# V projection issued at the end of the scan, and another order of weight loads

**Trace summary.** One profiled execution on the slowest core, in us unless ns is written; L12 is line 12 of the kernel. 1 busy time (PEld: TensorE's weight loads), 2 busy tenths in 40 slices (PEclk: granted clock), 3 DMA queues, 4 the chain that ended last, 5 costly groups with the idle time before them and its releaser, 6 DMA issues.

```text
span 675.8 us, 11376 instructions; the slowest of 8 cores (663.4 to 675.8 us)
## 1 busy us (share of the span) xinstructions
PE 484.3 (72%) x4264; PEld 248.5 (37%) x4264; DVE 320.2 (47%) x366; ACT 307.5 (46%) x410; POOL 182.7 (27%) x128
## 2 busy tenths in 40 slices
PE   1887736669385923236999299959889897929994
PEld 0111224224132411012555144426667575713441
DVE  4211243271777678516666100015858777632432
ACT  3323570126677676620332124346757676613332
POOL 1000000000232223222666300002625443443665
PEclk9988955679688977767999699988969698979998
DMA  7999548000000360000000621730000000005886
GB/s 195 308 299 311 175 125 123 1 1 0 0 1 0 38 88 1 0 0 0 1 1 1 87 39 54 195 125 2 3 3 2 3 2 3 3 3 171 295 304 225
DMA packets 18711, 53.88 MB, mean 80 GB/s; under 512 B 1377, under 2 KB 9697, under 8 KB 17505
## 3 DMA queue, kind: packets, MB, share of 16 engines
q1 hardware_dynamic: 11378, 44.77, 20.2%
q0 software_dynamic: 7280, 8.39, 9.5%
HBM read 51.06 MB, written 10.49 MB: 91 GB/s over the span
## 4 chain that ended last, share of the span: by engine, by line
PE 58%; DVE 15%; ACT 9%; DMA 9%; issue 6%; POOL 1%; POOLq 0%; DVEq 0%; ACTq 0%; SPq 0%
PE ps L828 9%; PE ps L607 8%; PE ps L435 6%; PE ps L715 5%; PE ps L764 5%; DMA big<-w_ada 5%; PE ps L643 4%; PE ps L426 4%; DVE big L478 4%; PE ps L336 4%; PE ps L769 4%; PE ps L484 4%; ACT big L719 2%; DVE big L727 2%; DMA big<-w_in 2%
## 5 line engine op out<-in xcount | busy, mean ns | idle before, releaser
L727 DVE TENSOR_TENSOR big<-big 128x1024 bf16<-128x1024 bf16 x76 | 82.9, 1122 | 93.5 <-ACT big L719 93.1
L719 ACT ACTIVATE big<-ps 128x1024 bf16<-128x1024 f32 x76 | 74.8, 1019 | 19.7 <-PE ps L715 12.7
L484 PE MATMUL ps<-big 128*128 128x512 f32 x64 | 42.8, 830 | 49.4 <-DVE big L478 49.4
L764 PE MATMUL ps<-big 128*64 128x32 bf16 (+1 forms) x984 | 68.3, 243 | 6.5 <-DMA big<-vscr 4.2
L607 PE MATMUL ps<-big 128*128 128x512 bf16 x256 | 61.7, 386 | 13.4 <-DVE big L578 13.4
L769 PE MATMUL ps<-big 128*64 128x32 bf16 (+3 forms) x800 | 68.5, 259 | 0.0
L336 PE MATMUL ps<-big 128*1 128x512 f32 x96 | 48.2, 657 | 25.6 <-ACT big L310 15.2
L780 POOL TENSOR_TENSOR big<-big 128x512 f32<-128x512 f32 x16 | 23.3, 1456 | 157.4 <-ACT big L719 87.3
L435 PE MATMUL ps<-big 128*128 128x512 bf16 x256 | 59.0, 391 | 8.8 <-POOL big L418 8.8
L828 PE MATMUL ps<-big 128*128 128x512 bf16 x256 | 58.3, 386 | 5.8 <-DVE big L802 4.4
L715 PE MATMUL ps<-big 64*128 64x32 bf16 (+1 forms) x984 | 52.2, 252 | 8.7 <-ACT big L719 7.0
(11 more groups left out here) (118 smaller groups left out, 681.6 us busy)
## 6 DMA issues: line engine op xcount, KB each, us to landing
big<-x SPq DMA_DIRECT2D x32, 512.0 KB, 6.3
big<-w_ada SPq DMA_DIRECT2D x8, 1536.0 KB, 18.0
out<-big SPq DMA_DIRECT2D x16, 512.0 KB, 4.2
big<-w_in POOLq DMA_DIRECT2D x6, 1024.0 KB, 13.7
big<-vscr SPq DMA_DIRECT2D x2, 2048.0 KB, 9.1
big<-w_out POOLq DMA_DIRECT2D x1, 2048.0 KB, 17.1
vscr<-big SPq DMA_DIRECT2D x1, 2048.0 KB, 11.0
big<-wbd SPq DMA_DIRECT2D x1, 512.0 KB, 4.8
```

The source lines that it names most:

```text
L484: OP("tensor", (lambda e, g=g, q=q, b=b: e.matmul(bank(b), lhsT=wbd[:, g * 4 + cj, :], rhs=XC[:, q * 512:(q + 1) * 512], start=True, stop= ...
L719: OP("scalar", (lambda e: e.activation(out=Pt[pt][0:Pn], in_=sview, func=AF.Exp, scale=0.125)), reads=[("pb", sb_), ("pb", sb_ + 1)], writ ...
L727: OP("vector", (lambda e: e.tensor_tensor(out=pv, in0=pv, in1=mview, op=ALU.mult)), reads=[("P", pt), "maskT"], writes=[("P", pt)])
L764: OP("tensor", (lambda e, of=of, lh=lh, rh=rh, st=first[a][0]: e.matmul(of, lhsT=lh, rhs=rh, start=st, stop=False, skip_group_check=True)) ...
```

**Old kernel.**

- time, median of 2 runs: 677.84 us (676.44 to 679.24)
- the profiled execution: 677.74 us; span of the slowest core 675.8 us
- busy, share of the span: PE 72%, PEld 37%, DVE 47%, ACT 46%, POOL 27%
- chain that ended last: PE 58%, DVE 15%, ACT 9%, DMA 9%, issue 6%

**Computes.**

```python
h = rms_norm(x, norm_pre) * (1.0 + scale) + shift          # scale, shift, gate from c @ w_ada
xa, ga, q, k, v, gb = jnp.split(h @ w_in, SPLIT_IDX, -1)   # six groups of 512 columns
xa = causal_depthwise_conv(xa, conv_w, conv_b)
ya = rg_lru(xa, ...) * silu(ga)                            # gates, then a scan along the sequence
ya = rms_norm(ya, norm_rec)
qh, kh = rotary(heads(q)), rotary(heads(k)); vh = heads(v) # 8 heads of 64
outs, lses = zip(*[dilated_attention(qh, kh, vh, w, d)     # (128,1), (512,4), (2048,16)
                   for (w, d) in DILATED_PATTERNS])
yb = rms_norm(combine(outs, lses) * silu(gb), norm_att)
x = x + gate * rms_norm(concat(ya, yb) @ w_out, norm_post) # S = 2048, D = 1024
```

**Change tried.** The V projection is taken out from between q/k and gb and cut into four batches of four blocks, through banks 4 to 7, which are issued in the last passes of the scan loop and behind it; `V1` is put where the two `XA` buffers lie, and its evictions wait for a snapshot of all engines' last operations, taken when the last convolution that reads the buffer has been issued. The weight slots are refilled in another order: V and K during the scan, Q after the fence, gb behind q/k; K is projected before Q. The store of V to DRAM and the load of `V2` are issued at the start of the q/k stage.

```diff
+        def v_mm(batch):
+            for q in range(4):
+                blk = 4 * batch + q
+                b = 4 + q
+                for kc in range(8):
+                    OP("tensor", (lambda e, kc=kc, b=b, blk=blk: e.matmul(bank(b), lhsT=hT[:, kc, blk * 128:(blk + 1) * 128],
+                                                                           rhs=Wsl[0][:, kc, :], start=(kc == 0), stop=(kc == 7))),
+                       reads=[("W", 0), ("hT", blk)], writes=[("pb", b)])
+
+        def v_evac(batch, dep):
+            for q in range(4):
+                blk = 4 * batch + q
+                b = 4 + q
+                OP("scalar", (lambda e, blk=blk, b=b: e.activation(out=V1[:, blk].rearrange("p h m -> p (h m)"), in_=bank(b), func=AF.Copy)),
+                   reads=[("pb", b)], writes=[("V", blk)], extra=dep)
...
                 if cjn == 3:
-                    load_w(2 + t % 2, t % 2)
+                    load_w(4 if t % 2 == 0 else 3, t % 2)
...
             if t < 8:
                 rec_act(t, ev)
+            if t in (7, 8):
+                v_evac(t - 7, xa_dead[0])
             if t + 1 < 8:
                 rec_conv0(t + 1)
                 rec_conv(t + 1)
+                if t + 1 == 5:
+                    xa_dead[0] = p.snapshot()
+                if t + 1 == 7:
+                    xa_dead[1] = p.snapshot()
+            if t in (6, 7, 8):
+                v_mm(t - 6)
             if t >= 1:
                 rec_s2c(t - 1)
+        v_evac(2, xa_dead[1])
+        v_mm(3)
+        v_evac(3, xa_dead[1])
...
+        load_w(2, 0)
+        OP("sync", lambda e: e.dma_start(out=vscr_d.rearrange("(b p) e -> p b e", p=128), in_=V1.rearrange("p b h m -> p b (h m)")),
+           reads=[("V", b) for b in range(NB)], writes=["vscr"], dma_sem="vs0")
+        OP("sync", lambda e: e.dma_start(out=V2.rearrange("p (n r) h m -> p n (r h m)", n=4),
+                                         in_=vscr_d.rearrange("(n i r) e -> i n (r e)", n=4, r=4)),
+           reads=["vscr"], writes=["V2"], dma_sem="vs1")
...
-            s, blk = i // NB, i % NB
+            s, blk = 1 - i // NB, i % NB
...
         pipeline(2 * NB, [(0, qk_a), (2, qk_c)])
-        load_w(4, 0)
         load_w(5, 1)
-        for blk in range(NB):
...
```

More of the change, by code:

```diff
@@ L36, in op, with snapshot @@
         return i
-    def fence(self, engs, keys=None):
+    def snapshot(self):
         last = {}
@@ L43, in fence @@
             last[("d", o["dma_sem"]) if o["dma_sem"] else ("e", o["eng"])] = i
-        dep = set(last.values())
+        return set(last.values())
+    def fence(self, engs, keys=None, dep=None):
+        if dep is None:
+            dep = self.snapshot()
         for e in engs:
@@ L542, in rec_s2c @@
                reads=[("yT", cj)], writes=[("SQall", cj)])
+        V1 = b16v(RA, NB * 512).rearrange("p (b h m) -> p b h m", b=NB, h=8)
+        def v_mm(batch):
[12 more added lines that the diff above has]
+                   reads=[("pb", b)], writes=[("V", blk)], extra=dep)
+        xa_dead = {}
         inproj_mm(0, 0)
@@ L584, in build_program @@
         cur[0] = RA
+        o_V = alloc(NB * 512 // 2)
+        assert o_V == RA
+        o_KT = alloc(4 * S // 2)
         o_QT = alloc(4 * S // 2)
-        o_KT = alloc(4 * S // 2)
-        o_V = alloc(NB * 512 // 2)
         o_V2 = alloc(NB * 512 // 2)
@@ L592, in build_program @@
         KT = b16v(o_KT, 4 * S).rearrange("p (j t) -> p j t", j=4)
-        V1 = b16v(o_V, NB * 512).rearrange("p (b h m) -> p b h m", b=NB, h=8)
         V2 = b16v(o_V2, NB * 512).rearrange("p (b h m) -> p b h m", b=NB, h=8)
```

**Effect.** Faster: a run takes 2.7% less time than it did.

The changed kernel takes 658.82 us (median of 11 runs), the kernel before 678.71 us (10 runs); the ratio is 0.973, 95% interval 0.968 to 0.977, about 18.5 us less. The medians take in some slower executions of both kernels (in the changed one the slowest cores of these had a granted clock near 0.83, against 0.86 to 0.87 elsewhere), while the ratio and the 18.5 us compare the others alone, means of 658.4 and 676.9 us. The profiled execution took 657.34 us, with a span of 655.4 us on its slowest core.

The account below looks back on a forecast made before the run. Two stretches were taken to bound it: weight wait, V and gb on TensorE behind q/k, and VectorE and ScalarE work ending the scan. -29.9 + 2.3 + 8 gave about -20 us, 658 us, 8 in 10 between 650 and 667.

Parts of the forecast that it names:

- V taken out behind q/k: Stretch behind the q/k projections: V's 29.90 us leave it, -29.9 us, while the weight wait remains.
- V in the tail of the scan: End of the scan: V sticks out 10 us, ones-matmuls give back 2 us, in all +8 us.
- cold gb: Behind the weight wait: gb starts cold, as V did, costing about 29.9 instead of 27.64 us, +2.3 us.
- What sticks out in the tail: Between gate matmuls and ones-matmuls: 20 us of idle TensorE take V's 29.90 us, and 10 us stick out.
- the ones-matmuls run warm: Norm behind V: 16 ones-matmuls at gb's pace take 3.5 us, where 13 took 5.38 us; -2 us.
- That TensorE's time sticks out, and not the evictions: Scan tail: evictions, 0.61 us each, mostly run under the matmuls; the few before the last logarithm delay a chain V outlasts.
- The weight wait stays: Behind q/k: gb's weight load still follows GpSimd's last q/k addition, so gb waits about the same 11.06 us.
- The way to slower: Scan tail: clock stays low, V takes 53 us, sticks out 33; Q weights 5 us late; 686 us; slower by over 2%: 0.04.

**Why the prediction was right.**

The forecast was 658 us, from -29.9 us for V taken out behind q/k, +8 us for V in the tail of the scan, and +2.3 us for a cold gb; 658.82 us were measured, and the gain was 18.5 us where about 20 were forecast. Warm and cold stand for TensorE at the full and at half its clock.

**The main cause.** V's projection, about 30 us of dense matmuls, moved under a stretch in which TensorE waited for the scan's last work on ScalarE, VectorE and GpSimd: 18.0 of its 27.6 us ran before GpSimd's last squares were done. Behind q/k, the way from the weight wait to attention became 27.5 us shorter (67.0 to 39.5 us, median of the cores; -29.9 + 2.3 = -27.6 was forecast); the tail of the scan became 8.7 us longer (36.0 to 44.7). With V taken out of the scan's tail and put behind the fence, and every other part of the change kept, the kernel took 679.17 us, 1.0005 of the kernel before: without the overlap nothing is left of the gain.

**What sticks out in the tail** was forecast as 10 us of V, less 2 us because the ones-matmuls run warm. It measured 8.7. Two terms of that step were off, by +2.7 and -2.3 us, and that they cancelled is luck. V was to start at 271.4 us, the end of the gate matmuls in the profile's chain that ended last; but that chain names only the four that released ScalarE, and four more follow, so V started at 274.11 us. And V was priced at its old 29.90 us, of which the first matmuls were cold; straight behind the gate matmuls it ran at the full clock (1.00) and took 27.63. The end, 301.74 us, was forecast as 301.3. The ones-matmuls behind it took 3.47 us for all 16, forecast 3.5.

**That TensorE's time sticks out, and not the evictions,** was said and holds for this size: the 128 V matmuls have no idle time before them in the trace, and the evictions delayed the scan's own chain by 0.4 us while V outlasted it by 9.6. With half of V's matmuls left out and all evictions kept the tail lost 9.5 us and the kernel took 648.69 us. There, evictions waiting behind the scan's functions on ScalarE held V by 2.9 us; the forecast that they don't matter is one about 128 matmuls, not a general one.

**The weight wait stays.** The forecast was that gb waits as long as V did before, since its load stands behind GpSimd's last q/k addition. On the slowest core the wait was 11.06 us before and 11.06 us after; that they agree so closely is chance, since the cores range from 8.1 to 11.5 and from 8.2 to 11.1 us. With the load of the gb weights issued in the middle of the q/k stage, gb started with the last transposes, and the kernel took 646.20 us.

**The cold gb** was put at 29.9 us and took 30.19: behind the wait its first matmuls run at the lower clock, as V's did before. With the wait removed gb was warm and took 27.65.

**The way to slower didn't come.** The forecast named 686 us for a low clock through the tail with a late load of the Q weights; its own terms (-29.9, +2.3, +33 and +5) add up to 688. The tail's granted clock was 1.00 from 274 to 302 us, and 27.63/128 = 0.216 us for 512 columns is the level of 2.4 GHz; the same shape took 5.38/13 = 0.41 us in the tail of the kernel before, the level of 1.2 GHz, behind 16.5 us of waiting for GpSimd. The Trainium skill (TensorE: Matmul & The Clock Gate, part 1, The HAM clock gate) says that the default is the throttled clock and that activity releases it; these two stretches agree, half the clock behind the wait and the full clock under V. The Q weights, issued at 319 us together with the store of V, were there in time: no wait for a weight load shows in the q/k stage, which took 64.2 us instead of 63.1. That 1 us was not forecast: its first 24 matmuls took 7.98 instead of 6.92 us behind nearly equal idle time (13.5 and 13.4 us). On every core 14 of them ran cold, 8 to 10 before; why is not settled here.

**What to carry to other kernels.**

A stage that depends on nothing of its neighbour is best issued under a stretch in which its engine waits for others; what it still costs is the part that outlasts the waiting, and a warm engine behind it gives a little back (here 1.9 us). Read the place where it may start from all instructions of the engine, since the chain shows only those that released somebody. And look what the moved stage had been waiting for: its wait can pass to the next stage unchanged, as the 11.06 us did here, and is then the next thing to take.

**What the hardware showed that was not expected.**

On each of the eight cores V ran at the full clock, granted 1.00 from its first matmul to its last, and in the five traces the granted clock is full or half on every core, never between. The Trainium skill (TensorE: Matmul & The Clock Gate, section Seeing it yourself) says that a die falls to 13/16 of the clock, 1.95 GHz, when three or more of its cores run dense matmuls. No run here shows whether that holds: 0.216 us for 512 columns is the level of 2.4 GHz, but each core's times count from its own first instruction, so the traces don't show whether three cores of a die were at dense matmuls at the same moment.

The start of q/k was the other surprise. Behind 13.5 us without a matmul 14 matmuls ran cold on every core of the changed kernel, behind 13.4 us 8 to 10 in the kernel before, so nearly equal waits cost different amounts of cold time.
